# One held entry of the expert weight ring moved into the first residual tiles, five entries held for the first gather

### What is the reference?

```python
def ec_moe(h, router_w, w_gate, w_up, w_down):          # h: 512 or 128 tokens x 1024
    cap = 2 * T // 16                                    # 64 sample tokens, 16 prompt tokens per expert
    aff = softmax(h @ router_w)
    gates, idx = top_k(aff.T, cap)
    xin = h[idx]                                         # the gather
    hid = silu(xin @ w_gate) * (xin @ w_up)              # 16 experts, 1024 x 1024 each
    out = hid @ w_down * gates[..., None]
    return zeros_like(h).at[idx].add(out)                # the scatter
...
for i in range(2):                                       # layer 0: convolution mixer, layer 1: SSD mixer
    x = layer_norm(ALPHA * x + gate * mixer(x * (1 + scale) + shift))
    x = layer_norm(ALPHA * x + gate * ec_moe(x * (1 + scale) + shift))
```

### Which lines change?

The order of the ring's places changes: the entry in the first half of `X` becomes place 12 and is loaded when the first two tiles of `X` are stored (a semaphore of its own, `z_early`). The two scratch places are now 13 and 14, `hT` is 15, the second half of `X` 16 and `ln_gb` 17; all five wait for the stored rows, the first gather and the remaining tiles of `X`. The other waits on `z_stored` are recounted.

```diff
@@
+HELD = 2 * R + NDEEP - 2            # 12
@@
         ents = [ring[i // 2 % R][:, (i % 2) * HALF:(i % 2 + 1) * HALF] for i in range(2, 2 * R + 2)] + deep \
-            + [hT_flat[:, ENT:2 * ENT], X_flat[:, 0:ENT], X_flat[:, ENT:2 * ENT], ln_flat]
+            + [hT_flat[:, ENT:2 * ENT], X_flat[:, ENT:2 * ENT], ln_flat]
+        ents.insert(HELD, X_flat[:, 0:ENT])
@@
-        HELD = 2 * R + NDEEP - 2
-        IN_X = 2 * R + NDEEP + 1     # 15
@@
                     if i == HELD:
+                        sp.wait_ge(s["z_early"], 32 * (L + 1))
+                    if i == HELD + 1:
                         sp.wait_ge(s["rows_stored"], 16 * NT * (L + 1))
-                    if i == IN_X:
-                        sp.wait_ge(s["z_stored"], 16 * (NT * (2 * L + 1) - 2 * L))
                         sp.wait_ge(gathered[0], 16 * (EXPERTS // 2 * L + 1))
+                        sp.wait_ge(s["z_stored"], 16 * (NT - 2) * (2 * L + 1))
                     sp.dma_start(ents[i % NE], w_moe[L, i]).then_inc(ent_landed[i % NE], 16)
@@
-            act.wait_ge(s["z_stored"], 16 * (2 * NT - 2))
+            act.wait_ge(s["z_stored"], 32 * (NT - 2))
@@
-                    .then_inc(s["z_late" if b == 2 and i >= 3 else "z_stored"], 16)
+                    .then_inc(s["z_early" if b != 2 and i < 2 else "z_late" if b == 2 and i >= 3 else "z_stored"], 16)
@@
-                pool.wait_ge(s["z_stored"], 16 * (NT * (2 * L + 1) - 2 * L))
+                pool.wait_ge(s["z_early"], 32 * (L + 1))
+                pool.wait_ge(s["z_stored"], 16 * (NT - 2) * (2 * L + 1))
```

More of the change, by code:

```diff
@@ L337, in build @@
         o_added = [sem(f"o_added{i}") for i in range(2)]
-        names = """tap_ready z_late route_tr pool_zero rows_loaded sq_zero first_landed xin_act rows_tr wo_high wo_low yT_low half_copied pool_step par_loaded cst_loaded ln_loaded ssdp_loaded state_loaded
+        names = """tap_ready z_early z_late route_tr pool_zero rows_loaded sq_zero first_landed xin_act rows_tr wo_high wo_low yT_low half_copied pool_step par_loaded cst_loaded ln_loaded ssdp_loaded state_loaded
             dve_step act_step fold_ready turn_mm turn_a turn_v adab_ready cond_ready ada_mm mrow_ready ada_tr mT_ready
```

### Where does the old version spend its time?

One profiled execution on the slowest core, in us unless ns is written; L12 is line 12 of the kernel. 1 busy time (PEld: TensorE's weight loads), 2 busy tenths in 40 slices (PEclk: granted clock), 3 DMA queues, 4 the chain that ended last, 5 costly groups with the idle time before them and its releaser, 6 DMA issues.

```text
span 2143.1 us, 37390 instructions
## 1 busy us (share of the span) xinstructions
PE 1995.7 (93%) x16084; PEld 1258.9 (59%) x16084; DVE 1320.0 (62%) x2394; ACT 480.1 (22%) x1101; POOL 212.9 (10%) x176
## 2 busy tenths in 40 slices
PE   8999689799999999878999999999969999999994
PEld 5554367345555444478697797796743465554443
DVE  1999986454564455367785684776955446545634
ACT  3122253100000000155354255235330000000002
POOL 1000002200000000100201101111050000000000
PEclk9999789899999999989999999999979999999997
DMA  8356705999999999922024123231199999999995
GB/s 351 138 225 262 337 0 212 353 405 394 400 400 396 394 403 395 368 88 82 30 99 108 53 74 81 85 85 38 69 393 406 394 396 403 394 393 399 400 401 177
DMA packets 85557, 561.56 MB, mean 262 GB/s; under 512 B 9360, under 2 KB 14496, under 8 KB 29456
## 3 DMA queue, kind: packets, MB, share of 16 engines
q1 hardware_dynamic: 71456, 508.88, 59.3%
q0 software_dynamic: 12496, 45.05, 8.4%
q10 hardware_dynamic: 1440, 5.24, 0.6%
HBM read 522.96 MB, written 36.18 MB: 261 GB/s over the span
## 4 chain that ended last, share of the span: by engine, by line
PE 70%; DVE 13%; DMA 10%; ACT 3%; issue 2%; POOL 1%; SPq 0%; ACTq 0%; DVEq 0%; POOLq 0%
PE bank L750 17%; PE bank L752 11%; DVE scr L1780 9%; PE bank L778 4%; PE bank L782 4%; DMA scr<-w_moe 4%; PE bank L906 3%; PE bank L907 3%; PE bank L909 3%; PE bank L785 3%; ACT scr L1537 2%; PE bank L1129 2%; PE bank L1124 2%; PE bank L1125 2%; PE bank L788 1%
## 5 line engine op out<-in xcount | busy, mean ns | idle before, releaser
L1851 DVE STREAM_TRANSPOSE scr<-scr 32x256 f32<-32x256 f32 x360 | 156.6, 435 | 355.6 <-DMA scr<-h_rows,slot_i 345.1
L750 PE MATMUL bank<-scr 128*16 128x512 f32 (+1 forms) x1872 | 271.8, 592 | 0.9 <-DMA scr<-w_moe 0.9
L752 PE MATMUL bank<-scr 128*32 128x512 f32 (+1 forms) x624 | 271.6, 592 | 0.0
L750 PE MATMUL bank<-ring,scr 128*32 128x512 f32 (+1 forms) x1656 | 245.6, 602 | 1.4 <-DVE scr L1958 1.2
L752 PE MATMUL bank<-ring,scr 128*32 128x512 f32 x552 | 245.4, 602 | 0.0
L1297 ACT ACTIVATE tmp<-bank 80x512 f32<-80x512 f32 x64 | 34.5, 588 | 923.1 <-PE bank L752 923.1
L1780 DVE SCALAR_TENSOR_TENSOR scr<-scr,par 128x640 f32<-128x640 f32 x240 | 196.6, 885 | 2.1
L1851 DVE STREAM_TRANSPOSE scr<-tmp 32x256 f32<-32x256 f32 x384 | 167.0, 435 | 12.2
L778 PE MATMUL bank<-scr 128*32 128x512 f32 (+1 forms) x816 | 141.6, 596 | 5.2 <-DVE hT L1899 5.1
L782 PE MATMUL bank<-scr 128*32 128x256 f32 x544 | 140.7, 381 | 0.0
L1590 POOL DMA_INDIRECT z_rows<-hT,slot_i x32 | 47.6, 1488 | 933.2 <-DVE hT L1899 933.2
(11 more groups left out here) (341 smaller groups left out, 4291.3 us busy)
## 6 DMA issues: line engine op xcount, KB each, us to landing
scr<-w_moe SPq DMA_DIRECT2D x172, 1024.0 KB, 25.5
ring<-w_moe SPq DMA_DIRECT2D x132, 1024.0 KB, 25.1
ring<-w_stream SPq DMA_DIRECT2D x38, 2048.0 KB, 10.0
X<-w_moe SPq DMA_DIRECT2D x40, 1024.0 KB, 25.4
hT<-w_moe SPq DMA_DIRECT2D x20, 1024.0 KB, 24.8
ln_gb<-w_moe SPq DMA_DIRECT2D x20, 1024.0 KB
ring<-w_stream SPq DMA_DIRECT2D x11, 1024.0 KB, 5.3
X<-z_rows SPq DMA_DIRECT2D x15, 512.0 KB, 5.9
```

Source lines behind the costliest of these rows:

```text
L750: pe.matmul(bank[b0 + i][g:g + m, :], xin[E % 2][:, k, g:g + m], w[:, i * 512:(i + 1) * 512], start=(k == 0), stop=(k == KC - 1))
L752: ins = pe.matmul(bank[b0 + i][96:96 + n, :], xin[E % 2][:, k, o:o + n], w[:, 3 * 512:4 * 512], start=(k == 0), stop=(k == KC - 1))
L1851: V.transpose(dst[q:q + 32, :, o:o + 32], src[o:o + 32, :].rearrange("p (k c) -> p k c", c=P)[:, :, q:q + 32]).then_inc(done, 1)
```

### How long did it take before?

| | |
|---|---|
| time, median of 3 | 2143.06 us (2141.21 to 2149.44) |
| profiled execution, own time | 2144.95 us |
| its span | 2143.1 us |
| PE busy | 1995.7 us (93%) |
| DVE busy | 1320.0 us (62%) |
| mean granted TensorE clock | 0.961 of full |
| expert stage, layer 0 | about 399 to 899 us |
| expert stage, layer 1 | about 1605 to 2106 us |

### Did it help?

About level: a run takes 0.24% more time than it did.

| | before | after |
|---|---|---|
| time, median of 20 runs | 2144.54 us | 2149.86 us |
| ratio of the runs, 95% interval | | 1.0024 (1.0017 to 1.0031) |
| profiled execution, own time | 2144.95 us | 2149.28 us |
| its span | 2143.1 us | 2147.5 us |
| PE busy | 1995.7 us (93%) | 1992.1 us (93%) |

The change costs 5.3 us, a quarter of a per cent. The forecast was 2144.5 us, 1.4 us over the median of 2143.06 us that it started from; the measured 2149.86 us lies just inside its range of 2137 to 2150. One of the 20 runs after took 6688.65 us and is left out of the ratio; the other 19 lie between 2147.49 and 2155.98 us.

A forecast was written before the change was run, and what follows sets the result against it. The prediction took the weight stream, not TensorE, to end both expert stages. Fuller and emptier stretches of the stream summed to plus 0 to 1 us in layer 0 and 1 to 2 in layer 1: 2144.5 us, range 2137 to 2150.

The forecast's parts named there:

- three entries beside the first gather slow it: Start of both expert stages: with the three 1 MB entries held, the gather takes 5 to 6 us, not 9.83 and 8.42.
- TensorE would start 4 and 3 us sooner: Start of the expert stages: the quicker first gather starts TensorE some 4 us sooner in layer 0, 3 in layer 1.
- delay the rows "a little": Handover from mixer to expert stage in layer 1: entry 12 delays the stored rows a little; no size given.
- a sooner start would be waited out again: End of both stages: the stream sets it; TensorE already waits late for entries, about 6 us in layer 0, 4 in layer 1.
- entry 12 fills the first dip and the hold opens another: Stream at stage start: entry 12 fills the first gap; five held entries leave about 5 us less filled in layer 0, 4 in layer 1.
- the sum: Net change over both expert stages: plus 0 to 1 us in layer 0, plus 1 to 2 in layer 1, near 2144.5 us.
- The rival: Most of each stage: TensorE sets the pace; 4 and 3 us plus about 2 of half clock spared, 2134 us; no chance of its own.

### Why it came out slower, and by more than forecast

The main cause: the change takes work from a stream of weights that has no slack. It holds five entries of 1 MB until the first gather has landed, and the DMA engines have next to nothing to do meanwhile, 8 us at 0 to 140 GB/s where both expert stages otherwise run at about 400. Of these, 2.4 us' worth in layer 0 and 3.9 in layer 1 come on top of the dips of before, and TensorE pays for it about 400 us later: over the stages its matmuls stood idle 4.9 and 5.1 us instead of 0.6 and 0.3, which is more than its sooner start (2.4 and 1.2 us) was worth. That the loss goes through the stream is shown by lightening it: with only 7/8 of each later entry loaded, the late idle time vanished and the same change made the kernel 7.0 us faster (2135.68 against 2142.65 us) instead of 5.3 us slower.

The hole has two makers. The hold opens it; entry 12 (in the first half of `X`), loaded early, makes it longer, because it shares the engines with the last row store, on which the gather and so the release of the held entries wait. With the hold taken out and the early entry kept, the kernel took 2147.35 us; with the hold kept and entry 12 put back behind the row stores, 2146.05 us. Neither half alone costs as much as both (2149.86 us).

The points of the forecast, one by one:

- The outcome lay within 0.5% of the kernel before, which had a chance of 0.88, and in the range of 2137 to 2150 us, but by only 0.14 us. The direction was reasoned. That the range held is partly luck: the forecast was 1.4 us slower, and 5.3 were measured.
- That three entries beside the first gather slow it was right. Held back, it took 3.98 and 3.86 us instead of 9.83 and 8.42; the forecast had 5 to 6.
- That TensorE would start 4 and 3 us sooner was too much: it was 2.4 and 1.2, counted from the last row store's issue. The forecast let entry 12 delay the rows "a little" in layer 1 and put the delay at nothing in layer 0. Measured, the last row store landed 11.1 us after its issue instead of 5.1 in layer 0, and 16.5 instead of 13.1 in layer 1. In layer 0 the gather had waited for GpSimd until then and now waited 4.0 us for this store. With the hold alone, and no early entry, the start was 5.3 and 4.5 us sooner.
- That a sooner start would be waited out again was right: even these 5.3 and 4.5 us made no faster kernel (2146.05 us against 2144.0). Its reason, that TensorE had slack (it "already waits for entries, about 6 us in layer 0 and 4 in layer 1"), was a misreading. Those are waits of weight loads, which run ahead; the matmuls waited 0.9 and 0.2 us. With the lighter stream the kernel before gained 1.4 us only, and with the early entry alone a start 1.5 and 2.7 us later cost 3.3 us. The two sides were nearly even: an advance of one alone brings next to nothing, a delay of either costs.
- That entry 12 fills the first dip and the hold opens another was right. Its size was the step that failed. Counted against 400 GB/s, the hole was to be 5 and 4 us; it was 6.9 in each layer (313, 20, 47, 117 and 123 GB/s in slices of 2 us; 363, 30, 0, 139, 63 and 106 in slices of 1.6). So the sum of "plus 0 to 1 us in layer 0, plus 1 to 2 in layer 1" measured about 1.1 us in layer 0 (2.4, less 1.3 taken back) and 3.9 in layer 1, about 5.0 together, beside the 5.3 measured.
- Part of the missing length is the early entry's: it moved the landing of the gather, and with it the release, out by 2.9 and 3.3 us against the kernel with the hold alone.
- Another part is that released entries don't bring bytes at once. Released at 395.70 and 1604.97 us, they left the rate at 123 GB/s to 398 us and at 106 to 1607, and at 418 and 403 only in the next slices: some 2 us that the sum didn't hold.
- The rival, that TensorE sets the pace and both early starts reach the end, was worth 2134 us. It is false for the full stream and nearly true for the light one, which came to 2135.68 us.

How entry and row stores share the engines is what the Trainium skill describes in "DMA: Bandwidth & Descriptors", under "Queues, rings and completion order": each DMA engine takes turns, packet by packet, between the queues that have work for it. The rows agree: entry 12 goes through SyncE's queue and the row stores through ScalarE's, and one does not wait for the other to end, but the last row store takes 6.0 us longer in layer 0 and 3.4 in layer 1 when the entry is in flight.

What stays open: the layer-by-layer sums rest on one profiled execution of each kernel, and executions of one kernel spread over 5 to 12 us, so a split by layer to about 1 us is not shown. That the two halves, 3.3 and 2.0 us, add up to just 5.3 us is no proof either: their intervals reach from 0.9 to 5.6 and from -0.4 to 4.3 us, and the changed kernel was timed beside other runs of the kernel before.

### What carries over to other kernels?

Where TensorE and the stream of weights are both full, find out how much slack each has before a wait is moved. When they are nearly even, speeding up one brings next to nothing and delaying either costs: a load held back for the sake of a short transfer is paid for, even hundreds of microseconds later. A load put early into a dip is not free either, if it shares the engines with a store that everything waits for. Take TensorE's slack from the waits of its matmuls and not from those of its weight loads. To find which side a loss goes through, make one side lighter and see whether the change's sign turns.

### What did the runs show of the hardware?

- One gather of 80 rows of 4 KB took 8.4 to 9.9 us beside three 1 MB loads, 4.8 to 5.5 us beside one, and 3.9 to 4.0 us beside none, with only the rest of a residual store under way. Two MB of load more cost the gather some 3 to 5 us.
- One 1 MB load issued 1 to 3 us ahead of a 0.5 MB store on another queue delayed the store's landing: in layer 0 from 5.1 us, in all three kernels without the early entry, to 10.1, 10.4 and 11.1 us in the three with it; in layer 1 from 11.8, 13.1 and 13.5 to 15.5, 16.3 and 16.5 us.
- A loss at the start of a balanced stage stays hidden for long: with 18 places in the ring TensorE met it only some 350 to 400 us on (idle 0.9 us of the 50 from 750 us, then 4.0 of the next 50).
- TensorE's granted clock was 0.50 (its 1.2 GHz level) from 396 to 400 us before the change and after it alike, after TensorE had stood idle for the gather. From 400 to 408 us the mean was 0.72 before and 0.87 after, when it started sooner: the earlier start also brought the full clock sooner, an estimated 0.15 x 8 = 1.2 us of full-speed work.
